# Gate and up of three FFN passes in Strassen's form, with the weight sums on GpSimd

## What was changed

In passes 2, 3 and 4 the first two slots (`NHEAD`, four column blocks) stay as they were. Each of the other nine slots is one pair of column blocks `j1`, `j2` for both token halves at once: a product of 2x2 blocks (column block by half of the 1,024 inputs; half of the inputs by half of the tokens), once for the gate (`w = 0`) and once for the up (`w = 1`), with seven block products of four matmuls in place of eight. Sums of activation blocks (`th`, and one in place in `hs`) are made by VectorE once a pass; sums of weight blocks by GpSimd, four operations of 128x1024 bf16 a slot. Partial sums are copied out of PSUM by ScalarE while the next product goes on accumulating in the same bank, and VectorE joins the parts. The five ring slots become three for raw weights and two for weight sums in these stretches. The down parts and the mixers keep their arithmetic.

```diff
+PAIRED = (2, 3, 4)
+NHEAD = 2
 def up_order(p):
     head = PASS_HEAD[p]
+    if p in PAIRED:
+        return [(jp, s) for s in PASS_SUBS[p] for jp in range(NHEAD)] + [(jp, 2) for jp in paired_jps(p)]
...
+RAW_SLOTS, SUM_SLOTS = (0, 1, 2), (3, 4)
...
+            def block_sums(k):                      # GpSimd
+                a, s = blocks_of(k), summed_of(k)
+                q.wait_ge(s_ring[SLOT_AT[k]], 16 * SLOT_NTH[k])
+                q.wait_ge(s_mm, MM.at("slot", SUMS_FREED_BY[k]))
+                e.tensor_tensor(out=s[:, 0], in0=a[:, 1, :, 0], in1=a[:, 1, :, 1],
+                                op=ALU.add).then_inc(s_gps, GP.did("s1", k))
+                q.wait_ge(s_gps, GP.at("s1", k))
+                e.tensor_tensor(out=s[:, 1], in0=s[:, 0], in1=a[:, 0, :, 0],
+                                op=ALU.subtract).then_inc(s_gps, GP.did("s2", k))
+                e.tensor_tensor(out=a[:, 1, :, 0], in0=a[:, 0, :, 0], in1=a[:, 1, :, 0],
+                                op=ALU.subtract).then_inc(s_gps, GP.did("s3", k))
+                q.wait_ge(s_gps, GP.at("s2", k))
+                e.tensor_tensor(out=s[:, 2], in0=a[:, 0, :, 1], in1=s[:, 1],
+                                op=ALU.subtract).then_inc(s_gps, GP.did("s4", k))
+
+            def stream(last):                       # GpSimd
+                while True:
+                    k = load()
+                    if is_summed(k - 1) and is_summed(k - 2):
+                        block_sums(k - 1)
+                    if is_summed(k) and not is_summed(k - 1):
+                        if k == last:
+                            return
+                        block_sums(k)
+                    if k == last:
+                        return
...
+            def paired(p, jp, side):                # TensorE
...
+                def product(bank, lhs, rhs, start):
+                    for c in range(4):
+                        ins = t.matmul(bank_ap(bank), lhs[:, c * 128:(c + 1) * 128], rhs(c),
+                                       start=start and c == 0, stop=c == 3, skip_group_check=True)
+                    return ins
...
+                def m6(w):
+                    q.wait_ge(s_act, AC.at("t1", p, jp, w))
+                    q.wait_ge(s_dve, DV.at("th", p, 1))
+                    q.wait_ge(s_gps, GP.at("s2", k))
+                    product(w, sm[:, 1, w], lambda c: th[:, 1, c], False).then_inc(s_mm, MM.did("m6", p, jp, w))
...
+                def m7(w):
+                    q.wait_ge(s_act, AC.at("t2", p, jp, w))
+                    q.wait_ge(s_dve, DV.at("th", p, 3))
+                    q.wait_ge(s_gps, GP.at("s3", k))
+                    product(w, a[:, 1, w, 0], lambda c: hs[:, c, 512:1024], False).then_inc(s_mm, MM.did("m7", p, jp, w))
+
+                def m4(w):
+                    q.wait_ge(s_dve, DV.at("c22", p, jp, w))
+                    q.wait_ge(s_dve, DV.at("th", p, 2))
+                    product(w, a[:, 1, w, 1], lambda c: th[:, 2, c], False).then_inc(s_mm, MM.did("m4", p, jp, w))
+
+                def m3(w):
+                    b = BANK.of("fifth", p, jp, w)
+                    q.wait_ge(s_act, AC.at("t3", p, jp, w))
+                    q.wait_ge(s_gps, GP.at("s4", k))
+                    product(b, sm[:, 2, w], rows(n1, 4, 1), False).then_inc(s_mm, MM.did("m3", p, jp, w))
+
+                for w in range(2):
+                    m1(w)
+                    m2(w)
+                    m6(w)
+                    step(side)
+                    m5(w)
+                    m7(w)
+                    m3(w)
+                    m4(w)
...
+            def paired(p, jp, side):                # ScalarE
...
+                kept("t1", 0, 0, "m1", (DV, ("a", p, j1, 0)))
+                kept("t2", 0, 0, "m6", (DV, ("a", p, j1, 1)))
+                step(side)
+                kept("t3", 0, BANK.of("fifth", p, jp, 0), "m5", (DV, ("a", p, j2, 1)))
+                silu_of("t1", j1, 0, "c11")
+                silu_of("t3", j2, 1, "c22")
+                step(side)
+                silu_of("t2", j1, 1, "c12")
+                i, before = WT.take(("t4", p, jp, 0), (DV, ("a", p, j2, 0)))
+                emptied(before)
+                q.wait_ge(s_mm, MM.at("m4", p, jp, 0))
+                e.activation(out=wt_ap(i), in_=bank_ap(0), func=AF.Silu).then_inc(s_act, AC.did("silu", p, j2, 0))
+                kept("t1", 1, 1, "m1", (DV, ("c11", p, jp, 1)))
+                step(side)
+                kept("t2", 1, 1, "m6", (DV, ("c12", p, jp, 1)))
+                kept("t3", 1, BANK.of("fifth", p, jp, 1), "m5", (DV, ("c22", p, jp, 1)))
+                step(side)
...
+            def paired(p, jp, side):                # VectorE
...
+                joined("c11", "t1", 0, t_ap("t1", 0), second(0), "m2")
+                step(side)
+                joined("c22", "t3", 0, t_ap("t3", 0), 0, "m7")
+                joined("c12", "t2", 0, t_ap("t2", 0), fifth(0), "m3")
+                step(side)
+                joined("c11", "t1", 1, bank_ap(second(1)), second(1), "m2")
+                product("t1", j1, 0, second(1), "c11")
+                step(side)
+                joined("c22", "t3", 1, bank_ap(5), 1, "m7")
+                product("t3", j2, 1, 5, "c22")
+                joined("c12", "t2", 1, bank_ap(fifth(1)), fifth(1), "m3")
+                product("t2", j1, 1, fifth(1), "c12")
+                product("t4", j2, 0, 1, None)
+                step(side)
```

More of the change, by code:

```diff
@@ L1 @@
 import contextlib
+import itertools
 import numpy as np
@@ L249, with paired_jps, is_summed, ring_places @@
 SLOT_NO = {x: k for k, x in enumerate(SLOT_LIST)}
+RAW_SLOTS, SUM_SLOTS = (0, 1, 2), (3, 4)
+def paired_jps(p):
+    return range(NHEAD, NJ // 2) if p in PAIRED else range(0)
+def is_summed(k):
+    ph, name = SLOT_LIST[k]
+    return ph in PAIRED and name[:2] == "GU" and int(name.split("_")[1]) >= NHEAD
+def ring_places():
+    at, nth, freed_by = {}, {}, {}
+    sums_at, sums_freed_by = {}, {}
+    holds = {i: -1 for i in range(RING_SLOTS)}
+    loads = {i: 0 for i in range(RING_SLOTS)}
+    n_sums = 0
+    for k, (ph, name) in enumerate(SLOT_LIST):
+        if ph in PAIRED and (name[:2] == "GU" or name[-2:] == "_0"):
+            allowed = RAW_SLOTS
+        elif name in ("WO0", "WO1"):
+            allowed = (SUM_SLOTS[int(name[-1])],)
+        else:
+            allowed = range(RING_SLOTS)
+        i = min(allowed, key=lambda x: (holds[x], x))
+        at[k], freed_by[k], nth[k] = i, holds[i], loads[i]
+        loads[i] += k > 1
+        nth[k] = loads[i]
+        holds[i] = k
+        for x in (k - 1, k):
+            if x >= 0 and is_summed(x) and x not in sums_at and (x == k - 1 or not is_summed(x - 1)):
+                i = SUM_SLOTS[n_sums % 2]
+                n_sums += 1
+                sums_at[x], sums_freed_by[x] = i, holds[i]
+                holds[i] = x
+    return at, nth, freed_by, sums_at, sums_freed_by
+SLOT_AT, SLOT_NTH, SLOT_FREED_BY, SUMS_AT, SUMS_FREED_BY = ring_places()
 UNITS = [([(-1, 0, 4)], (0, 128, 128), True),
@@ L335, in mg_ap, with wt_ap, blocks_of, summed_of @@
             return areg[:, za_off(m) + s * 1024: za_off(m) + s * 1024 + 512]
+        th = Vt[:].rearrange("p b r -> p (b r)")[:, 0:6144].rearrange("p (n c t) -> p n c t", n=3, c=4)
+        def wt_ap(i):
+            if i < NTMP:
+                return ftmp[:, i, :]
+            if i < NTMP + 2:
+                return ring[:, SUM_SLOTS[i - NTMP], 3072:4096].bitcast(F32)
+            return Pt[:, 1, :].bitcast(F32)
+        def blocks_of(k):
+            return ring[:, SLOT_AT[k], :].rearrange("p (j w h c) -> p j w h c", j=2, w=2, h=2)
+        def summed_of(k):
+            return ring[:, SUMS_AT[k], 0:3072].rearrange("p (n w c) -> p n w c", n=3, w=2)
         def xp_ap(kc):
@@ L393, in build_nc @@
         AC = Count(s_act, tables.get("ac"))
+        NWT = 8
+        WT = Turns(NWT, tables.get("wt"))
         DV = Count(s_dve, tables.get("dv"))
@@ L457, in gpsimd_engine, with load @@
             slots = iter(range(len(SLOT_LIST)))
[L459 to L466, removed]
+            def load():
+                k = next(slots)
+                i = SLOT_AT[k]
+                o, size = SLOT_OFF[SLOT_LIST[k][1]]
+                if SLOT_FREED_BY[k] >= 0:
+                    q.wait_ge(s_mm, MM.at("slot", SLOT_FREED_BY[k]))
+                e.dma_start(out=ring[:, i, 0:size], in_=wst[:, o:o + size]).then_inc(s_ring[i], 16)
+                return k
+            def block_sums(k):
[23 more added lines that the diff above has]
+                        return
             def sums(nid):
@@ L508, in gpsimd_engine @@
             next(slots)
[L509 to L516, removed]
+            for w, p in (("A", 2), ("B", 4)):
+                stream(SLOT_NO[p, f"GU2_{NHEAD}"])
+                for nid in NORM_OUT[w]:
+                    sums(nid)
+                block_sums(SLOT_NO[p, f"GU2_{NHEAD}"])
+            stream(len(SLOT_LIST) - 1)
         def tensor_engine(t):
```

(129 more changed lines are left out.)

## What the kernel has to compute

```python
def swiglu(x, w_gate, w_up, w_down):                     # w_gate, w_up: 1024 x 2816
    return (jax.nn.silu(x @ w_gate) * (x @ w_up)) @ w_down

x = x + 0.5 * swiglu(rmsnorm(x, ffn1_norm), ffn1_w_gate, ffn1_w_up, ffn1_w_down)
h = rmsnorm(x, mix_norm)
...                     # pooling mixer and chunked attention of h, gated, merged, W_out
x = x + 0.5 * swiglu(rmsnorm(x, ffn2_norm), ffn2_w_gate, ffn2_w_up, ffn2_w_down)
return rmsnorm(x, final_norm)
```

## Baseline

| what | before |
|---|---|
| time, median of 3 runs (lowest to highest) | 1496.21 us (1492.71 to 1583.76) |
| profiled execution: span of the slowest core | 1491.2 us |
| spans of all cores | 1490.2 to 1491.4 us |
| TensorE matmul busy | 1465.8 us, 98% of the span |
| VectorE, ScalarE, GpSimd busy | 596.6, 451.4, 107.7 us |
| chain that ended last: TensorE's share, and that of the gate and up line L658 | 94%, 45% |

### Its profile

The page is one execution under the profiler, slowest core; times in us unless marked ns, Lnnn a source line. Parts: engine busy times, 40 slices in busy tenths (PEclk is TensorE's granted clock), DMA queues, the critical chain, the costliest instruction groups (busy, mean ns, idle before and its releaser), DMA issues.

```text
span 1491.2 us, 20465 instructions; the slowest of 8 cores (1490.2 to 1491.4 us)
## 1 busy us (share of the span) xinstructions
PE 1465.8 (98%) x7613; PEld 683.6 (46%) x7738; DVE 596.6 (40%) x956; ACT 451.4 (30%) x683; POOL 107.7 (7%) x169
## 2 busy tenths in 40 slices
PE   9999999999999999999999999999999999999997
PEld 5444444444444444444444444444444444444445
DVE  3435546122537655322335322224637656221125
ACT  5223112211357534123123211112457534111112
POOL 3000000000000004000000000000000014000000
PEclk9999999999999999999999999999999999999999
DMA  9963456999650554744375994255530753543333
GB/s 198 192 127 55 59 85 103 193 169 140 110 80 2 89 91 90 123 66 64 59 136 86 196 202 64 46 78 86 84 61 2 112 87 50 93 73 60 59 50 113
DMA packets 32031, 142.87 MB, mean 96 GB/s; under 512 B 2880, under 2 KB 5312, under 8 KB 21568
## 3 DMA queue, kind: packets, MB, share of 16 engines
q0 software_dynamic: 19728, 119.28, 50.7%
q1 hardware_dynamic: 12208, 22.28, 5.2%
HBM read 248.25 MB, written 8.39 MB: 172 GB/s over the span
## 4 chain that ended last, share of the span: by engine, by line
PE 94%; DVE 2%; issue 1%; DMA 1%; ACT 1%; POOL 0%; DVEq 0%; ACTq 0%; POOLq 0%
PE ps L658 45%; PE ps L674 21%; PE ps L540 10%; PE ps L776 7%; PE ps L839 4%; PE ps L822 2%; PE ps L798 2%; DMA xs<-xT 1%; PE ps L544 1%; DVE hs L1234 1%; PE ps L721 1%; PE ps L622 0%; PE ps L737 0%; DVE areg L1234 0%; DVE xs L1561 0%
## 5 line engine op out<-in xcount | busy, mean ns | idle before, releaser
L658 PE MATMUL ps<-hs,ring 128*128 128x512 bf16 x3041 | 669.2, 379 | 3.6
L658 PEld LDWEIGHTS ps<-hs,ring 128*128 128x128 bf16 x3104 | 303.3, 98 | 367.3 <-issue 2.4
L674 PE MATMUL ps<-areg,ring 128*128 128x512 bf16 x1488 | 328.7, 379 | 1.6
L1341 DVE TENSOR_TENSOR areg<-ftmp,ps 128x512 bf16<-128x512 f32 x154 | 105.5, 687 | 404.4 <-PE ps L658 387.3
L674 PEld LDWEIGHTS ps<-areg,ring 128*128 128x128 bf16 x1518 | 148.4, 98 | 178.2
L1044 ACT ACTIVATE ftmp<-ps 128x512 f32<-128x512 f32 x154 | 91.9, 597 | 397.0 <-PE ps L658 396.9
L466 POOL DMA_DIRECT2D ring<-wst x122 | 64.6, 530 | 1293.1 <-PE ps L658 622.0
L970 ACT ACTIVATE sqt<-xs 128x512 bf16<-128x512 f32 x89 | 55.9, 629 | 261.8 <-DVE xs L1364 173.9
L540 PE MATMUL ps<-areg,ring 128*128 128x512 bf16 (+1 forms) x534 | 116.5, 367 | 0.5
L1364 DVE SCALAR_TENSOR_TENSOR xs<-ps,xs 128x512 f32<-128x512 f32 x53 | 36.6, 690 | 124.2 <-PE ps L674 124.2
L776 PE MATMUL ps<-hs,ring 128*128 128x512 bf16 x376 | 83.4, 379 | 0.4
(11 more groups left out here) (109 smaller groups left out, 899.4 us busy)
## 6 DMA issues: line engine op xcount, KB each, us to landing
ring<-wst POOLq DMA_DIRECT2D x80, 1024.0 KB, 10.6
ring<-wst POOLq DMA_DIRECT2D x40, 704.0 KB, 7.3
xs<-xT SPq DMA_DIRECT2D x3, 2048.0 KB, 22.9
outT<-xs SPq DMA_DIRECT2D x12, 512.0 KB, 24.0
areg<-xT SPq DMA_DIRECT2D x3, 1536.0 KB, 13.8
xs<-xT POOLq DMA_DIRECT2D x8, 512.0 KB, 13.1
outT<-xs SPq DMA_DIRECT2D x8, 256.0 KB, 3.1
ring<-wst POOLq DMA_DIRECT2D x6, 256.0 KB, 13.5
```

Source lines behind the costliest of these rows:

```text
L658: ins = t.matmul(bank_ap(b), ring[:, k % RING_SLOTS, base + kc * 128:base + (kc + 1) * 128], hs[:, kc, cols], start=(kc == 0), stop=(kc == 7))
L674: ins = t.matmul(bank_ap(b), ring[:, sl, j * 128:(j + 1) * 128], a_ap(j, s), start=(j == 0), stop=(j == NJ - 1))
L1341: e.tensor_tensor(out=a_ap(j, s), in0=ftmp[:, TMP.of("silu", p, j, s), :], in1=bank_ap(BANK.of("up", p, j, s)), op=ALU.mult).then_inc(s_dv ...
```

## Measured

New time over old: 1.0196, so slower.

The changed kernel took 1530.76 us (median of 5 runs, 1511.37 to 1771.11) beside 1494.71 us before: 1.0196 times as long, 95% interval 1.013 to 1.0263. It is slower, where 1477 us was forecast; whether by more than 2% this interval leaves open.

The account below looks back on a forecast made before the run. The prediction took TensorE to bound the gate and up line. From 1494 us it took 46.6 for saved matmuls, added 27 for waits and 2 for sums and edges: 1476, likeliest 1477 us, 8 in 10 between 1463 and 1496.

Parts of the forecast that it names:

- The saved matmuls: TensorE, gate and up line: 56 matmuls in place of 64 for each of 27 slots, 216 fewer, 46.6 us less.
- waits between products: TensorE waits for copies or joins before continuing: m6 and m7 about 0.13 us each, m4 0.22; 27 us in all.
- sums and edges: The sums of activations and the edges of the passes may cost 2 us.
- the term for one slot: TensorE's hand-offs to ScalarE and VectorE between products in one slot: estimated loss 1.0 us.
- just keeps up: GpSimd's four weight sums, about 10.5 us, with load and waits 11.5 us a slot, fit 13.1 us, one slot ahead.
- The feared outcome: Strided bf16 sums take GpSimd 3.4 us each, a slot 14.5 us; about 1,515 us; slower by over 2%: chance 0.10.

Follow-up runs that it names:

- a later series: The changed kernel unaltered, run again on the same chip beside the kernel before (1492.91 us): 1510.67 us, ratio 1.0114.

## Afterwards

### Why the prediction was wrong

**The main cause.** The forecast was 1477 us, between 1463 and 1496; the measured 1530.76 us, and 1510.67 in a later series, lie above it. The saved matmuls were worth what was forecast, and two costs gave back more. GpSimd's weight sums hold up VectorE instructions that have both operands in SBUF, and TensorE waits for these at the starts of the passes and in the middle of pass 2; this cost 26.6 us where the forecast had 2 and turned a gain into a loss. With the sums left out the kernel took 1484.09 us and was faster than before (1494.78); with the sums alone added to the old kernel it took 1515.93 us, 21 us slower.

```text
kernel before                                       1494.8
216 matmuls saved (no waits between, no sums)       1449.3   -45.5   forecast -46.6
+ waits between products                            1484.1   +34.8   forecast +27
+ weight sums on GpSimd                             1510.7   +26.6   forecast + 2 for sums and edges
```

The last step is from another series, whose kernel before took 1492.9 us, so it may be off by about 2 us. Without the waits between products the sums cost 21.5 us (1449.31 to 1470.78), so about 5 us of the 26.6 arise only where both come together: with the sums a steady slot (one pair of column blocks, 56 matmuls) takes 13.32 us instead of 13.11, 5.7 us over 27 slots. By the starts of matmuls on core 0, the waits between products lengthened the up parts of passes 2, 3 and 4 by 15.7, 9.9 and 9.9 us, and the sums by a further 12.7, 9.9 and 4.1.

**What the matmuls save: right.** 216 matmuls of 0.216 us, 46.6 us, was forecast; with both costs taken away the kernel ran at 1449.31 us.

**What the waits between products cost: right in kind, 7.8 us too small.** The forecast added up the end of a product, ScalarE's copy and TensorE's restart, and came to 1.0 us a slot. Without the sums a slot took 13.11 us and without the waits 12.09, 1.02 us apart: the term for one slot was right. 27 slots make 27.5 us, and 5.9 of the other 7.3 us fall into one slot of pass 2, which took 21.4 us beside 14.5 without the waits: there ScalarE computes the scale of pass 3's norm, with two table loads of 1.28 us, between two copies, and TensorE waits 4.1 us for the second. The forecast priced the steady slot and not the side work that passes through the same chain.

**GpSimd "just keeps up": right, and the wrong question.** Its operations took 2.16 to 2.21 us, quicker than the forecast's 2.6, and a slot's work 9.2 us of 13.3. The feared outcome, sums of 3.4 us each that set the pace, did not come; that its 1,515 us lies near the measured time is chance. What failed is the step that gave the sums of activations and the edges of the passes 2 us and gave the weight sums no cost as long as GpSimd keeps up: it treated engines as independent as long as each has time. The weight sums cost 26.6 us. VectorE's eight norm applications at the start of pass 3 took 11.76 us beside the sums and 5.39 without them, additions of 0.69 us up to 2.4, a cast of 0.43 us 2.15. Two waits of TensorE, 5.0 and 5.9 us, followed. The second lies in that same slot of pass 2, which with the sums took 29.1 us in the later series instead of 21.4. Holding the first sums of each pass back until the norm had been applied gave 9.7 us (1500.93 us), although all the sums were still made.

**Not a slower TensorE stream.** With the sums running but the waits between products taken away, 56 matmuls took 12.09 us, 0.216 each.

**What stays open.** Why a steady slot takes 13.32 us with the sums and 13.11 without them. In the slot of pass 2 from 641.07 to 654.39 us TensorE starts 0.25 us after the end of the first two copies and 0.14 after the later ones; two such delays of 0.11 us make up the difference. In the program a wait for GpSimd stands behind the wait for these copies, which fits but was not tried alone. And the 20 us between 1510.67 and the first series' 1530.76 have no shown cause.

### What to carry to other kernels

When work moves to an idle GpSimd, check not only whether GpSimd can keep up, but which VectorE instructions in the same stretch take both operands from SBUF, and what waits for them; here operations with one operand in PSUM kept 0.69 us, while additions with both in SBUF took up to 2.4 us instead of 0.69, and a cast 2.15 instead of 0.43. If the work must stay there, put its start behind the norm work at the start of the pass: one wait gave back 9.7 us. And where a product continues in a bank that another engine must read first, look for more than one short product to put between, which no run here tried: one product of four matmuls (0.86 us) hid all but 0.13 to 0.24 us of each hand-off, and over 27 slots that still took 27.5 us of the 45.5 saved.

### What the runs showed of the hardware that was not expected

In this trace a long wait of TensorE is paid again in its clock. The view by stages of the changed kernel, core 0 (stretch, its length, busy us and count of TensorE, weight loads, VectorE, ScalarE and GpSimd, then granted clock, DMA share and GB/s): before the wait of 5.9 us and behind it.

```profile
676.00:684.00 8.00, 7.91 (x36) 3.10 (x35) 5.85 (x9) 4.27 (x9) 3.65 (x3) 1.00 0.09 17
...
692.90:697.60 4.70, 4.70 (x14) 1.74 (x13) 0.69 (x1) 1.33 (x3) 0.58 (x1) 0.56 0.00 0
```

The granted clock was 1.00 (2.4 GHz) while TensorE was busy, and 0.56, mostly the lower level of 1.2 GHz, after it had stood: 14 matmuls took 4.7 us, where 14 x 0.216 are 3.0. The page "TensorE: Matmul & The Clock Gate" of the Trainium skill, Part 1, gives 1.2 GHz as the clock of an idle array; the trace agrees.

The hold-up works both ways: GpSimd's sums took 2.12 us alone and 2.38 to 2.57 beside the norm's applications, so each engine slowed the other, VectorE by far the more.
